# Bias as a factor behind the exponential, near pairs placed singly between far ones, and new orders of work around them, in an eight-core transformer block

### Which function is being tuned?

```python
u = rms_norm(h, norm_mix_pre)                        # h is x: 16384 x 1024
q_n, kc_n, vc_n, ks_n, vs_n, kw_n, vw_n, g_n, q_s, k_s, v_s, gate_a, gate_b = split(u @ w_in)
kc, vc = compress_kv(kc_n), compress_kv(vc_n)        # 32 tokens, stride 16: gelu(flat @ w1) @ w2
# per chunk of 128 queries, 2 groups of 4 heads of 64:
pc = masked_softmax(q @ kc * scale, cmp_end <= t)    # "cmp"; summed over heads and blocks: block scores
idx = top_k(score, 16)                               # 16 blocks of 64 keys; first and last two forced
ss = q @ kg * scale + bias_tab[t5_bucket(tq - pos)]  # "sel"
p_s = masked_softmax(ss, pos <= tq)
sw = q @ kwc * scale + bias_w                        # "win": the last 512 keys
p_w = masked_softmax(sw, mask_w)
o_a = gs0 * (pc @ vc) + gs1 * (p_s @ vg) + gs2 * (p_w @ vwc)
o_b = swa_sink_attention(...)                        # "swa": the last 128 keys, with bias and a sink
y = sigmoid(gate_a) * (o_a @ w_up_nsa) + sigmoid(gate_b) * (o_b @ w_up_swa)
h = h + rms_norm(y @ w_out, norm_mix_post)
f = square(relu(rms_norm(h, norm_mlp_pre) @ w_mlp_in)) @ w_mlp_out
h = h + rms_norm(f, norm_mlp_post)
```

### What was edited?

- Attention, bias: for 7 of the 8 near tiles of a selection pass and 3 of the 5 tiles of a win pass the bias matmul is gone. The bias table is put through the exponential once, and VectorE multiplies the probabilities by it in place, after ScalarE and before the value matmul. The last near tile, the first and last win tile (with masks) and the swa tiles keep the matmul.
- Attention, order: a selection pass takes its 4 near pairs singly, one in each quarter. The values of a pair run one pair later than before, with 4 probability buffers for 3. The second cmp pass of a chunk stands behind win and swa, and norm, band, pick, trb and fin work is moved to named sixteenths of the selection passes. Loads for win and swa have semaphores of their own.
- Stage A: the copies of window keys go from ScalarE to VectorE, their matmuls stand ahead of the value matmuls, a large memset is cut to what is read, and the compression inputs are stored in runs of 128 elements where it was 32. Stage C reads them in another layout (matmul columns 4 elements apart), and the query stores are all issued by SyncE.
- Stages E and F are one, with no meeting of the engines between them: 12 gate units go ahead, then each is put behind an output unit; the first load of E is issued at the end of the attention.

```diff
@@ -58,6 +58,14 @@
 
     def width(self, pi):
         return min(2, self.n - 2 * pi)
+
+    def tile(self, pi):
+
+        if self.kind != "sel":
+            return 2 * pi
+        far, step = self.npair - 4, self.npair // 4
+        near = pi // step
+        return 2 * (far + near) if pi % step == step - 1 else 2 * (pi - near)
...
     def block(self, j):
 
         k, put = j + 1, self.put
+        c, w, s = {}, {}, {}
         if k < NOWN:
-            c, w, s = [], [], []
-            for g in range(2):
-                c.append(self.run("cmp", k, g, self.ch[k].nct))
-                w.append(self.run("win", k, g, 5))
-                s.append(self.run("swa", k, g, 2))
+            made = {"cmp": c, "win": w, "swa": s}
+            order = "c0 w0 s0 c1 w1 s1" if j < 0 else "c0 w0 s0 w1 s1 c1"
+            for o in order.split():
+                kind, g = {"c": "cmp", "w": "win", "s": "swa"}[o[0]], int(o[1])
+                made[kind][g] = self.run(kind, k, g, {"cmp": self.ch[k].nct, "win": 5, "swa": 2}[kind])
             put(w[0], 0, Work("band", c[0], half=0))
-            if j >= 1:
-                put(w[0], 1, Work("norm", self.by["sel", j - 1, 1]))
             put(w[0], 2, Work("band", c[0], half=1))
-            if j >= 1:
-                put(s[0], 0, Work("fcopy", j=j - 1))
-            if j == 0:
-                put(w[0], 1, Work("pick", self.by["cmp", 0, 0]))
-                put(s[0], 0, Work("pick", self.by["cmp", 0, 1]))
-            put(c[1], 0, Work("norm", c[0]))
-            put(w[1], 0, Work("band", c[1], half=0))
-            put(w[1], 1, Work("norm", w[0]))
+        if j < 0:
+            put(w[0], 1, Work("norm", c[0]))
+            put(w[1], 0, Work("band", c[1], half=0), Work("norm", w[0]))
+            put(w[1], 1, Work("norm", s[0]))
             put(w[1], 2, Work("band", c[1], half=1))
-            if j == 0:
-                put(c[1], 0, Work("trb", j=0, g=0))
-                put(w[1], 0, Work("trb", j=0, g=1))
-            put(s[1], 0, Work("norm", s[0]))
-            if j == -1:
-                put(s[1], 0, Work("norm", c[1]), Work("norm", w[1]), Work("norm", s[1]))
-        if j < 0:
             return
+        if j == 0:
+            c0, w0, s0 = (self.by[n, 0, 1] for n in ("cmp", "win", "swa"))
+            put(w[0], 0, Work("norm", c0))
+            put(w[0], 1, Work("pick", self.by["cmp", 0, 0]))
+            put(w[0], 2, Work("norm", w0), Work("pick", self.by["cmp", 0, 1]))
+            put(s[0], 0, Work("norm", s0))
+            put(w[1], 0, Work("trb", j=0, g=0))
+            put(w[1], 1, Work("trb", j=0, g=1))
         S = [self.run("sel", j, g, self.ch[j].nkt) for g in range(2)]
-        if k == NOWN:
-            put(S[0], 1, Work("norm", self.by["sel", j - 1, 1]))
-            put(S[0], 3, Work("fcopy", j=j - 1))
-            put(S[1], 2, Work("norm", S[0]))
+        n = S[0].npair
+
+        def at(pos, *work):
+
+            if n < 16:
+                p = pos * n // 16
+                put(S[p // n], p % n, *work)
+            else:
+                put(S[pos // 16], pos % 16, *work)
+
         if j >= 1:
-            put(S[0], 1 if k < NOWN else 6, Work("fin", j=j - 1, half=0))
-            put(S[0], 2 if k < NOWN else 8, Work("fin", j=j - 1, half=1))
+            before = Work("norm", self.by["sel", j - 1, 1])
+            put(s[0], 0, before) if k < NOWN else at(0, before)
+            at(1, Work("fcopy", j=j - 1))
         if k < NOWN:
-            put(S[0], 3, Work("norm", c[1]))
-            put(S[0], 5, Work("norm", w[1]))
-            put(S[0], 7, Work("norm", s[1]))
-            put(S[0], 9, Work("pick", c[0]))
-            put(S[0], 14, Work("pick", c[1]))
-            put(S[1], 1, Work("norm", S[0]))
-            put(S[1], 2, Work("trb", j=k, g=0))
-            put(S[1], 3, Work("trb", j=k, g=1))
+            at(2, Work("band", c[1], half=0))
+            at(3, Work("norm", c[0]))
+            at(4, Work("band", c[1], half=1))
+            at(5, Work("norm", w[0]))
+            at(7, Work("norm", s[0]))
+            at(9, Work("pick", c[0]))
+            at(11, Work("norm", s[1]))
+            at(16, Work("norm", c[1]))
+            at(17, Work("trb", j=k, g=0))
+            at(18, Work("pick", c[1]))
+        at(21, Work("norm", S[0]))
+        if j >= 1:
+            at(22, Work("fin", j=j - 1, half=0))
+        if k < NOWN:
+            at(23, Work("norm", w[1]))
+            at(24, Work("trb", j=k, g=1))
+        if j >= 1:
+            at(26, Work("fin", j=j - 1, half=1))
...
             NB = 32
-            dst = [t.ap().rearrange("p (s n) -> p s n", s=16) for t in (kcnT, vcnT)]
+            dst = [t.ap().rearrange("p (w n l) -> p w n l", w=4, l=4) for t in (kcnT, vcnT)]
             wk_in, wv_in, ww_in, hv_sem = sem("wk_in"), sem("wv_in"), sem("ww_in"), sem("hv_in")
             xt_in = [[sem(f"xt{i}{h}_in") for h in range(2)] for i in range(2)]
             squared, stat_done, ln_done, rs_done, u_done = sem("a_squared"), sem("a_stat"), sem("a_ln"), sem("a_rs"), sem("a_u")
@@ -313,12 +336,11 @@
                 POOL.memset(ones[:], 1.0).then_inc(init_done, 1)
                 POOL.memset(epst[:], EPS).then_inc(init_done, 1)
                 POOL.dma_start(out=WK[:], in_=w_K.ap()).then_inc(wk_in, 16)
+                POOL.memset(VAf[:, NCH * 130:], 0.0).then_inc(init_done, 1)
+                POOL.memset(VA[:, :, :, 64:65], 1.0).then_inc(init_done, 1)
                 POOL.wait_ge(xt_in[0][1], 16)
+                POOL.dma_start(out=WW[:], in_=w_W.ap()).then_inc(ww_in, 16)
                 POOL.dma_start(out=WV[:], in_=w_V.ap()).then_inc(wv_in, 16)
-                POOL.dma_start(out=WW[:], in_=w_W.ap()).then_inc(ww_in, 16)
-                POOL.memset(VAf[:], 0.0).then_inc(init_done, 1)
-                POOL.wait_ge(init_done, 3)
-                POOL.memset(VA[:, :, :, 64:65], 1.0).then_inc(init_done, 1)
                 POOL.memset(KC[:], 0.0).then_inc(init_done, 1)
                 POOL.memset(VCf[:], 0.0).then_inc(init_done, 1)
                 POOL.wait_ge(init_done, 6)
...
-                    SP.wait_ge(stg_done, 2 * tb + 2)
+                    SP.wait_ge(stg_done, 4 * tb + 4)
                     for i in range(2):
-                        SP.dma_start(out=dst[i][:, :, tb * 32:(tb + 1) * 32],
-                                     in_=stg[s][:, i, :].rearrange("p (s n) -> p s n", s=16)).then_inc(stg_out[s], 16)
+                        SP.dma_start(out=dst[i][:, :, tb * 32:(tb + 1) * 32, :],
+                                     in_=stg[s][:, i, :].rearrange("p (w n l) -> p w n l", w=4, l=4)).then_inc(stg_out[s], 16)
...
@@ -429,22 +451,11 @@
                         ACT.wait_ge(mm_done, tb + 1)
                         if tb >= 2:
                             ACT.wait_ge(stg_out[s], 32 * (tb // 2))
-                        ACT.activation(stg[s][:, i, :].rearrange("p (s n) -> p s n", s=16),
-                                       pp[:].rearrange("p (n s) -> p s n", s=16), AF.Copy).then_inc(stg_done, 1)
-                    j = tb // 2
-                    b = j % 2
-                    if s == 0:
-                        ACT.wait_ge(kw_mm, tb + 1)
-                        if j >= 2:
-                            ACT.wait_ge(own_out[b], 96 * (j // 2))
-                        ACT.activation(kst[b][:, 0:128], p_w[:, 0:128], AF.Copy).then_inc(kw_copied, 1)
+                        for b in range(2):
+                            ACT.activation(stg[s][:, i, 256 * b:256 * b + 256].rearrange("p (u n l) -> p u n l", u=2, l=4),
+                                           pp[:].rearrange("p (n u l b) -> p b u n l", u=2, l=4, b=2)[:, b], AF.Copy).then_inc(stg_done, 1)
                     if tb + 2 < NB:
                         square(tb + 2)
-                    if s == 1:
-                        ACT.wait_ge(kw_mm, tb + 1)
-                        ACT.activation(kst[b][:, 128:640], p_w[:], AF.Copy).then_inc(kw_copied, 1)
-                        ACT.wait_ge(k2_mm, j + 1)
-                        ACT.activation(k2st[b][:], p_kcn[:, 0:256], AF.Copy).then_inc(k2_copied, 1)
...
+                    if s == 0:
+                        if j >= 2:
+                            DVE.wait_ge(own_out[b], 96 * (j // 2))
+                        DVE.tensor_copy(kst[b][:, 0:128], p_w[:, 0:128]).then_inc(kw_copied, 1)
+                    else:
+                        DVE.tensor_copy(kst[b][:, 128:640], p_w[:]).then_inc(kw_copied, 1)
+                        DVE.wait_ge(k2_mm, j + 1)
+                        DVE.tensor_copy(k2st[b][:], p_kcn[:, 0:256]).then_inc(k2_copied, 1)
                     DVE.wait_ge(v_mm, tb + 1)
                     if s == 0:
                         v0 = p_v0[:, 0:384].rearrange("p (t g d) -> p t g d", t=3, g=2)
                         v1 = p_v1[:, 0, 0:256].rearrange("p (k g d) -> p k g d", k=2, g=2)
...
+                    if tb:
+                        PE.wait_ge(kw_copied, tb)
+                    c0 = 384 if s == 0 else 0
```

(206 more changed lines are left out.)

761 lines of the change are left out of this document (347 added, 414 removed).

### What does the profiler show before the change?

One profiled execution on the slowest core, in us unless ns is written; L12 is line 12 of the kernel. 1 busy time (PEld: TensorE's weight loads), 2 busy tenths in 40 slices (PEclk: granted clock), 3 DMA queues, 4 the chain that ended last, 5 costly groups with the idle time before them and its releaser, 6 DMA issues.

```text
span 2965.1 us, 48908 instructions; the slowest of 8 cores (2953.2 to 2965.1 us)
## 1 busy us (share of the span) xinstructions
PE 2695.7 (91%) x16288; PEld 1440.7 (49%) x16288; DVE 920.9 (31%) x2230; ACT 1718.7 (58%) x1918; POOL 102.1 (3%) x185
## 2 busy tenths in 40 slices
PE   6898887878899999999999999999979987999997
PEld 3454443332333333333333333333348775888886
DVE  3564553105534322321230312120003544223322
ACT  4453442113677888888879888889953333233222
POOL 2000001001000000000000000000000000000000
PEclk9999998887999999999999999999989998999999
DMA  8888886654433321222110000000144353000100
GB/s 202 211 215 217 214 215 142 125 122 74 68 64 57 50 40 23 46 41 35 22 28 6 16 17 9 5 5 5 57 130 158 93 167 126 30 30 30 58 16 29
DMA packets 306013, 237.06 MB, mean 80 GB/s; under 512 B 193376, under 2 KB 282080, under 8 KB 296656
## 3 DMA queue, kind: packets, MB, share of 16 engines
q1 hardware_dynamic: 267584, 165.09, 20.8%
q0 software_dynamic: 29056, 63.85, 11.5%
q10 hardware_dynamic: 9136, 4.98, 0.7%
HBM read 223.22 MB, written 73.20 MB: 100 GB/s over the span
## 4 chain that ended last, share of the span: by engine, by line
PE 73%; SPq 8%; DVE 7%; DMA 5%; issue 4%; ACT 2%; POOL 1%; DVEq 0%; ACTq 0%; POOLq 0%
PE psS L933 20%; PE psO L950 17%; PE pH L1498 8%; PE pF L1516 8%; SPq L355 6%; PE psS L935 4%; PE pG L1202 4%; PE p_h L702 2%; PE pZ L1228 2%; DMA xt<-xb 2%; DVE tE L1326 1%; PE p_v L540 1%; PE psM L976 1%; PE p_q L689 1%; DMA qs_d<-qst 1%
## 5 line engine op out<-in xcount | busy, mean ns | idle before, releaser
L892 ACT ACTIVATE PT<-psS 128x1024 bf16<-128x1024 f32 x1216 | 1172.3, 1011 | 254.2 <-PE psS L935 181.5
L933 PE MATMUL psS<-QA,KT 127*128 127x512 bf16 (+1 forms) x2176 | 669.8, 379 | 3.3 <-ACT PT L892 2.3
L950 PE MATMUL psO<-PT,VAf 128*128 128x512 bf16 x2176 | 649.7, 379 | 5.9 <-DVE OT L1061 4.7
L1061 DVE CAST OT<-psO 65x512 bf16<-65x512 f32 x128 | 87.9, 687 | 918.8 <-PE psO L950 899.6
L950 PEld LDWEIGHTS psO<-PT,VAf 128*128 128x128 bf16 x2176 | 210.2, 98 | 271.7 <-issue 24.5
L933 PEld LDWEIGHTS psS<-QA,KT 127*128 127x128 bf16 (+1 forms) x2176 | 153.2, 96 | 356.1 <-issue 321.6
L1498 PE MATMUL pH<-u,W1m 128*128 128x256 bf16 x2048 | 229.0, 274 | 14.0 <-POOLq L257 14.0
L460 DVE SCALAR_TENSOR_TENSOR uT<-xt,gn,rs 128x512 bf16<-128x512 f32 x256 | 172.5, 747 | 214.0 <-ACT rs L417 204.8
L1516 PE MATMUL pF<-hid,KT 128*128 128x256 bf16 x2048 | 224.9, 273 | 0.0
L1498 PEld LDWEIGHTS pH<-u,W1m 128*128 128x128 bf16 x2048 | 201.3, 98 | 38.3 <-issue 14.2
L1516 PEld LDWEIGHTS pF<-hid,KT 128*128 128x128 bf16 x2048 | 200.4, 98 | 23.2
(11 more groups left out here) (188 smaller groups left out, 2474.4 us busy)
## 6 DMA issues: line engine op xcount, KB each, us to landing
xt<-xb SPq DMA_DIRECT2D x64, 1024.0 KB, 8.6
w_d<-w_m POOLq DMA_DIRECT2D x64, 256.0 KB, 4.8
xoE<-xT_own SPq DMA_DIRECT2D x8, 1024.0 KB, 5.9
W1m<-w_d POOLq DMA_DIRECT2D x2, 4096.0 KB, 21.2
ht_d<-xoE SPq DMA_DIRECT2D x8, 1024.0 KB, 5.1
hT<-ht_d SPq DMA_DIRECT2D x8, 1024.0 KB, 6.0
KT<-w_d POOLq DMA_DIRECT2D x2, 4096.0 KB, 13.7
out<-hT SPq DMA_DIRECT2D x8, 1024.0 KB, 4.4
```

Source lines behind the costliest of these rows:

```text
L892: ACT.activation(probs(ps, pi), psS[q % 2][:, 0:ps.width(pi), :].rearrange("p a c -> p (a c)"), AF.Exp).then_inc(exp_done, 1)
L933: mm = PE.matmul(psS[q % 2][:, h2, :], lhsT, rhs, start=True, stop=not biased)
L950: mm = PE.matmul(psO[ps.idx % 2][:], v, pr[:, h2 * 512:(h2 + 1) * 512], start=(i == 0), stop=(i == ps.n - 1))
L1061: DVE.tensor_copy(OT[ps.idx % NOT][0:65, :], psO[ps.idx % 2][0:65, :]).then_inc(evacuated, 1)
```

### How long did it take before?

| | |
|---|---|
| time, 3 runs | median 3040.42 us (2969.67 to 3063.34) |
| the profiled execution | 2966.7 us, span of its slowest core 2965.1 us |
| PE busy | 2695.7 us, 91% |
| ACT busy | 1718.7 us, 58% |
| DVE busy | 920.9 us, 31% |
| chain that ended last | PE 73%, SPq 8%, DVE 7%, DMA 5%, issue 4%, ACT 2% |

### What did the forecast say?

TensorE and ScalarE were taken to limit the attention in turns. Gains of 120 (attention), 45 (A), 10 (C) and 45 us (E and F) sum to 220 off 2966.7, about 2750, put higher at 2775 us; range 2685 to 2875.

### Faster or slower?

Slower: a run takes 0.58% more time than it did.

The changed kernel took 2985.86 us (median of 4 runs, 2980.87 to 3133.55); the ratio to before is 1.0058, with a 95% interval of 1.0033 to 1.0082. It is slower by about half a per cent, where 2775 us was forecast.

A forecast was written before the change was run, and what follows sets the result against it.

The forecast's parts named there:

- VectorE's multiplications would be mostly hidden: Attention: 192 multiplications, 120 us in all on VectorE, mostly hidden because it has room and values run a pair later.
- strongest way to the other side: Attention: VectorE's weights come late, near pairs stall TensorE, its clock falls; strided columns slow compression: 3050 us; over 2% slower 0.02.
- Half of the 240 us that ScalarE waited for scores: Attention: about half of ScalarE's waits behind bias matmuls and other scores goes, 120 us less.
- a near pair between far ones hides under ScalarE: Selection passes: with 67 us of bias matmuls off TensorE, near pairs set singly hide the rest under ScalarE.
- The small work moved into far stretches: Attention: band work moves into far stretches where TensorE has some slack; within the 120 us, no size of its own.
- Strided columns: Stage C, compression: faster stores and loads set against strided matmul columns, a net gain of 10 us.
- The first stage: Stage A: window-key waits and the shorter memset's cost gone, DMA share falling as stores have fewer pieces: 45 us gained.
- TensorE's waits for window copies: Stage A: TensorE's 34.7 us of waits for window-key copies behind ScalarE's squares are gone, part of 45 us.
- The busy share of the DMA engines: Stage A: the share of 0.82 falls because stores have a quarter of the pieces, part of 45 us.
- The last stages: Stages E and F, 775 us: interleaved gates, an early first load and no meeting of engines give back 45 us.

### Why was the prediction wrong?

The forecast was 2775 us, faster by 6 to 7%; the kernel came out slower by 0.6%. The main cause is the attention, which was to give 120 us and cost 38: the multiplications handed to VectorE, thought to be mostly hidden, cost 112 us there, where the bias matmuls that they replace cost 65 us in the same order of work. The second is the stage of the compression, which was to give 10 us and cost 64. The gains of the first stage (55 us for 45 forecast) and of the last ones (31 for 45) did not quite pay for that. Of the 236 us between the forecast sum and the measured stages, 158 are the attention's, 74 the compression's.

**The attention.** The step that failed is that VectorE's multiplications would be mostly hidden, since VectorE had room and the values run a pair later. With the multiplications left out, the attention takes 1466 us instead of 1578: they cost 112 us, though they last 115 us in all (120 were forecast) on an engine busy for a third of the time. A share of busy time says nothing of when the engine is free: VectorE works through its queue in order, and where a multiplication stands behind a pick (the choice of the 16 blocks, 3 us of VectorE in the case looked at) or a normalization, it is late. TensorE then waits with the value matmul at the head of its own queue, and the next scores, ready to run, stand behind it; ScalarE runs dry; and many of the gaps are followed by spells at half clock, 76 us of them against 1 before from 250 us into the attention on. Half speed for 76 us costs at most 38 us; that is an estimate, and the clock's share was not measured apart. With the multiplications cut to 8 columns of 512 but left in their places, which took 84 of their 115 us away, the attention still took 1534 us: 44 us go with the duration, and 68 with the place and the rest of the duration. The forecast named this chain as its strongest way to the other side, but gave only 7 in 100 to anything but a gain of over 2%.

The gain itself was sized too high as well. Half of the 240 us that ScalarE waited for scores was to go, 120 us. With no bias work at all on these tiles, on either engine, the attention was 74 us shorter than before, and the kernel took 2876 us, just past the slow end of the range. In the changed kernel ScalarE's waits for the same scores are 235 us, and those in the cmp passes grew from 6 to 58 us.

**Near pairs singly.** The second step that failed is that a near pair between far ones hides under ScalarE, because TensorE has slack there on average. Put in a row again, the near pairs made the attention 46 us shorter with the factor and 8 us shorter with matmuls, and those 8 us lie in the short passes of chunk 1. There are two score buffers: the scores of a pair start when the exponential two pairs back has ended, and have one exponential, 0.96 us, to be done. A far pair's scores need 0.59 us and the hops between the engines about 0.3 us, so by this estimate 0.07 us is left, and nothing can be saved up. In the case looked at, four matmuls took 1.03 us and left ScalarE idle for 0.33 us; over many near pairs the pace was 1.39 us alone and 1.33 us in a row, against 0.96 us for far ones. The mean slack of TensorE, about 0.1 us in each far pair (four matmuls at 0.21 us, an estimate), never adds up to anything that a longer job could use. And with the factor, single places in each quarter meet more of VectorE's other work: 55 waits of TensorE for VectorE, against 25 in a row. That it is the norm, band and pick work at the beginning of the passes fits the one such wait that was looked at, but was not tried by moving that work.

**The small work moved into far stretches.** Also expected to be hidden there. The new order with matmuls and near pairs in a row took 1523 us where the old one took 1540: 17 us for new places, second cmp pass and later values together. The two were traced in different sessions, and the kernel before was itself some 12 us slower in the later one, so the size is uncertain. Which of them gave it was not tried apart.

**The compression.** "Strided columns" were in the sum as a small term against faster stores and loads, without a price. They are the largest loss of any stage: matmuls of 512 columns, 4 elements (8 bytes) apart, went from 380 to 632 ns in the records, and the stretch of 256 of them from 59 to 120 us, at full clock. With the old layout and all else as changed it was 59 us again, and the whole stage 63 us shorter.

**The first stage.** The size was near, partly by luck: of the three reasons given, one is borne out. The forecast gave TensorE's waits for window copies, 34.7 us, and the shorter memset as gains beside the longer runs of the stores. With the copies and the memset as changed and only the layout of the compression inputs put back, short runs and all, the stage took 475 us, 5 more than before (traced in another session, so a few us either way are not shown): the wait for copies turned into one for the loads of x. So next to nothing of the 55 us came without the longer runs, which halved the packets under 512 B. Whether longer runs alone would give all of it, with the copies left on ScalarE, was not tried. The busy share of the DMA engines was to fall from 0.82 and rose to 0.89, at 238 GB/s where it was 203: the stage moved the same bytes in less time. The Trainium skill, "DMA: Bandwidth & Descriptors", "Why small descriptors are slow (HBM only)", says that each packet has a fixed cost; this case agrees: 98304 packets fewer and a stage limited by its loads 60 us shorter. But the same edit that makes the runs long sets the columns apart, and the two sums, +60 and -63 us, cancel.

**The last stages** gave 31 us, 781 to 750, where 45 were forecast, by interleaved gates, an earlier first load and no meeting of the engines. Which of the three gave how much was not tried.

So the sum of the attention reads: 1540 us before; 17 less by the new order; 8 more by single near pairs; 47 more by factor in place of matmul; 1578. The last two terms depend on the order in which they are taken. In the same new order, with near pairs in a row, the factor took 1532 us and the matmuls 1523, 9 us apart, which is close to what the readings can tell. Single pairs with matmuls cost 8 us. Both together cost 55 us, so 38 of them come from the two in combination: multiplications at single places. It is in that combination that TensorE waits for VectorE 55 times, against 25 with the pairs in a row. The changed kernel with its near pairs in a row took 2941 us, 0.987 of the kernel before: that edit alone gives back all that the attention lost.

### What carries over to other kernels?

- Work handed to an engine with idle time is hidden only if it is at the head of that engine's queue when its input comes, or soon after. Ask what stands before it and how long that lasts, not how busy the engine is; and ask what stands behind the one who waits.
- Between two engines with two buffers, the slack of a step is one step's time less the other engine's work and hops for that step. It can't be saved up over steps: spreading long steps between short ones gained nothing here (1531 us against 1523 in a row).
- Two changes that are cheap alone can be dear together: 8 us for single near pairs, 9 for the factor, 55 for both. Try them apart and together.
- A layout has two ends. Price the read side (columns apart in a matmul) from a run before taking the gain of the write side: here they were 63 and 60 us.

### What did the runs show of the hardware?

- A moving operand with columns 8 bytes apart ran at 0.45 us a matmul of 512 columns (28.95 us for 64 in the chain of waits) instead of 0.22 with the columns side by side, at full clock. The Trainium skill, "SBUF — State Buffer", "Door 1: The DMA port swizzle", puts SBUF lines at 16 bytes and lets bf16 be strided by 8 elements for free; by that rule nothing would change at 4 elements. This measurement differs by a factor of two, and it decides.
- TensorE's clock fell to its lower level, 1.2 GHz, after many idle spells of 2 us among otherwise busy work: the granted clock read 0.71 from 1580 to 1585 us, right behind the wait of 2.21 us, and matmul pairs lasted 1.06 us instead of 0.59. In the changed kernel, from 250 us into the attention on, the 8 cores together had 128 idle spells of TensorE of over 2 us, and behind 84 of them the clock fell within 5 us of the restart. The kernel before had none that long there, 176 between 1 and 2 us, and no fall behind any of them; its long stretch read 1.00.
- The 192 multiplications of bf16 probabilities by a bf16 table took 115 us on VectorE, 0.69 us for 1024 columns and 0.42 us for 512. Cut to 8 columns of each 512 they still took 31 us, 0.16 us each.
